# Front with four resident adaLN blocks, unmodulated transposes beside them, in-place modulation by two engines, and gate blocks from step 75

**Trace summary.** One profiled execution on the slowest core, in us unless ns is written; L12 is line 12 of the kernel. 1 busy time (PEld: TensorE's weight loads), 2 busy tenths in 40 slices (PEclk: granted clock), 3 DMA queues, 4 the chain that ended last, 5 costly groups with the idle time before them and its releaser, 6 DMA issues.

```text
span 2018.2 us, 29127 instructions
## 1 busy us (share of the span) xinstructions
PE 1847.9 (92%) x11204; PEld 1306.5 (65%) x11204; DVE 1372.5 (68%) x2793; ACT 531.5 (26%) x1179; POOL 662.7 (33%) x518
## 2 busy tenths in 40 slices
PE   5699989965998989999999979989999999998998
PEld 2366756312888876699888868978865555543443
DVE  2380753665454434779999998998879988965642
ACT  1401231333232211111101025544444444400000
POOL 0000000000000000036545666657767777754510
PEclk8899889987898889999999989989999999998999
DMA  9121110522000006048999999989999999999973
GB/s 387 54 73 53 32 32 11 193 99 105 3 3 2 2 35 259 22 173 312 372 328 365 341 361 358 375 310 391 380 398 408 405 405 394 408 409 409 407 262 132
DMA packets 126697, 477.66 MB, mean 237 GB/s; under 512 B 14288, under 2 KB 15184, under 8 KB 123488
## 3 DMA queue, kind: packets, MB, share of 16 engines
q0 software_dynamic: 73728, 268.47, 34.8%
q1 hardware_dynamic: 52832, 207.34, 27.4%
HBM read 469.45 MB, written 6.31 MB: 236 GB/s over the span
## 4 chain that ended last, share of the span: by engine, by line
PE 46%; DVE 26%; DMA 9%; POOL 8%; ACT 5%; issue 5%; SPq 1%; DVEq 0%; ACTq 0%; POOLq 0%
PE psum L379 46%; POOL arena L1488 8%; DMA arena<-in_peer_u,idxG 6%; DVE arena L2082 4%; DVE arena L2096 4%; DVE arena L1616 1%; DMA arena<-in_peer_v 1%; DVE arena L1816 1%; DMA arena<-in_pos 1%; DVE arena L2011 1%; ACT arena L1130 1%; DVE arena L2007 1%; DVE arena L2014 1%; DVE arena L1817 1%; DMA arena<-in_peer_ut 1%
## 5 line engine op out<-in xcount | busy, mean ns | idle before, releaser
L379 PE MATMUL psum<-arena 64*64 64x64 f32 (+7 forms) x10986 | 1821.6, 341 | 155.9 <-DVEq L1510 42.3
L379 PEld LDWEIGHTS psum<-arena 128*128 128x128 f32 (+3 forms) x10986 | 1281.6, 179 | 689.4 <-issue 485.5
L1488 POOL DMA_INDIRECT arena<-in_peer_u,idxG x256 | 310.0, 1211 | 992.0 <-DVEq L1510 885.1
L1488 POOL DMA_INDIRECT arena<-in_peer_v,idxG x256 | 352.2, 1376 | 274.8 <-DVE arena L2096 235.0
L2096 DVE SCALAR_TENSOR_TENSOR arena<-arena 128x1024 f32<-128x1024 f32 x254 | 324.9, 1279 | 52.9 <-DMA arena<-in_peer_v,idxG 49.0
L2082 DVE CUSTOM_DVE_ANT_0 arena<-arena 128x1024 f32<-128x1024 f32 x256 | 312.8, 1222 | 67.1 <-DMA arena<-in_peer_u,idxG 65.6
L1410 ACT ACTIVATE arena<-iota,arena 128x128 f32<-128x128 f32 x512 | 162.5, 388 | 112.5 <-PE psum L379 112.3
L1402 ACT ACTIVATE arena<-psum 128x512 f32<-128x512 f32 x64 | 38.2, 597 | 343.6 <-PE psum L379 325.0
L1415 ACT ACTIVATE arena<-arena 128x512 f32<-128x512 f32 x128 | 92.4, 722 | 4.2
L1816 DVE COPY_PREDICATED arena<-levels,psum 128x256 f32<-128x256 uint8 x60 | 26.7, 445 | 78.9 <-PE psum L379 77.1
L2039 DVE TENSOR_TENSOR arena<-iota,arena 128x256 f32<-128x256 f32 x128 | 54.0, 422 | 17.2 <-PE psum L379 17.0
(11 more groups left out here) (219 smaller groups left out, 834.6 us busy)
## 6 DMA issues: line engine op xcount, KB each, us to landing
arena<-in_peer_ut SPq DMA_DIRECT2D x128, 512.0 KB, 6.7
arena<-in_peer_v SPq DMA_DIRECT2D x128, 512.0 KB, 6.7
arena<-in_ada_w SPq DMA_DIRECT2D x16, 1024.0 KB, 5.4
arena<-in_w_in SPq DMA_DIRECT2D x25, 512.0 KB, 3.5
arena<-in_ada_w SPq DMA_DIRECT2D x4, 2048.0 KB, 12.9
arena<-in_wq SPq DMA_DIRECT2D x16, 512.0 KB, 15.4
h_scratch<-arena SPq DMA_DIRECT2D x8, 512.0 KB, 8.0
arena<-in_peer_u,idxG POOLq DMA_INDIRECT x256, 8.0
```

The lines of the kernel that those rows point to most:

```text
L379: return pe.matmul(o, l, r, start=start, stop=stop, **k)
L1488: e.indirect_dma_start(rows_in[row % ROWS_IN], None, table, bass.IndirectOffsetOnAxis(ap=idxG[:, tile, c:c + 1], axis=0))\
```

**Timings so far.**

| | before |
|---|---|
| median of 3 runs | 2011.02 us (2006.74 to 2028.92) |
| the profiled execution | 2020.01 us, span 2018.2 us |
| TensorE (PE) busy | 1847.9 us, 92% |
| VectorE (DVE) busy | 1372.5 us, 68% |
| ScalarE (ACT) busy | 531.5 us, 26% |
| GpSimd (POOL) busy | 662.7 us, 33% |
| moved by DMA | 477.66 MB, mean 237 GB/s |

**Task.**

```python
h = x + sincos_2d(SEQ)
m  = (silu(c) @ ada_w + ada_b).reshape(1, 6, 1, 1024)       # adaLN: shift, scale, gate, twice
mc = (silu(c_ctx) @ ada_w + ada_b).reshape(6, 1, 1024)
pl = modulate(rmsnorm(h, norm_mix_g), m[:, 0], m[:, 1]) @ w_in       # modulate: h * (1 + scale) + shift
pc = modulate(rmsnorm(ctx, norm_mix_g), mc[0], mc[1]) @ w_in
y  = concat(conformer(pl_a), chunk_mlp(pl_b), mamba2(pl_c, pc_c), rwkv7(pl_d, pc_d))
h  = h + m[:, 2] * (y @ w_out)
f  = modulate(rmsnorm(h, norm_ffn_g), m[:, 3], m[:, 4])
# PEER, per token and 8 heads: top 16 of 128x128 product keys, gate = softmax(top)
act = gelu(u_tab[idx] . f) * gate
h  = h + m[:, 5] * sum(act * v_tab[idx])
out = rmsnorm(h, final_g)
```

**Patch.** All four adaLN blocks have areas of their own, are loaded among the token tiles, and one wait of a DMA for a free slot is gone. Transposes of unmodulated rows stand between the adaLN products on TensorE. VectorE evicts the first half of each transposed tile and ScalarE the second; then each modulates its half of XT in place, latents first, and the first projection tile waits for one k slice at a time. The adaLN bias comes as 16 columns instead of 1 MB of broadcast rows. Only pad edges are cleared, h is saved after the first four projection weights are issued, and small parameters are waited for later. In the expert stage gate operations start at step 75 instead of 77 and come in twos at every sixth step up to 111, with no skipped step before 130 (before: 112); ScalarE's GELUs of gathered dots are placed later.

```diff
@@ -49 +49 @@
...
 QUERY_ORDER = (0, 1, 2, 3)
-GATES_FROM = 77
+GATES_FROM = 75
 
@@ -62 +62 @@
...
 
-EXPS_AT = {7: 2, 20: 3, 43: 1}
+EXPS_AT = {7: 2, 20: 3, 48: 1}
 SCORE_DOTS_AT = {(2, 3): 0}
-DOTS_AT = {0: 1, 12: 2, 23: 3, 33: 4, 40: 5, 47: 6, 54: 7, 60: 8}
-GATE_DOTS_AT = {7: 9, 20: 10, 34: 11, 47: 12, 60: 13}
+DOTS_AT = {0: 1, 12: 2, 23: 3, 34: 4, 42: 5, 51: 6, 59: 7}
+GATE_DOTS_AT = {5: 8, 18: 9, 31: 10, 45: 11, 58: 12}
 
@@ -87 +87 @@
...
 _last = {}
-_count = {"ada_slot0": 32, "ada_slot1": 32, "w_slot3": 96, "x4": 32, "x5": 32}
+_count = {"ada_slot0": 16, "ada_slot1": 16, "w_slot3": 96, "x4": 32, "x5": 32}
 _area_sem = {119: "ada_slot0", 111: "ada_slot1", 103: "w_slot3", 95: "x4", 87: "x5", 159: "w_slot3", 167: "x5"}
@@ -99 +99 @@
...
                   ("mup", 9), ("mun", 9), ("w0", 4), ("a0", 4), ("kk", 2), ("ka", 2), ("rk", 2),
-                  ("gng", 2), ("gnb", 2), ("cng", 2)):
+                  ("gng", 2), ("gnb", 2), ("cng", 2), ("modb", 16)):
     COLS[_name] = (_n, _c)
@@ -180 +180 @@
...
         Xst = [at(k, D) for k in (48, 52, 56, 60, 64, 68)]
-        Pst = [at(k, D) for k in (72, 76, 80, 154)]
+        Pst = [at(k, D) for k in (72, 76, 80, 159)]
         XN = [at(179 + 4 * i, D) for i in range(2)]
-        sqs = at(158, D)
+        sqs = at(5, D)
         levels_f = at(163, 2 * LEVELS, Q)
-        adaA = [at(32, KT, 512), at(127, KT, 512)]
-        silA = at(146, KT, P)
+        adaA = [at(kb, KT, 512) for kb in (32, 127, 13, 143)]
+        ada_sem = ("ada_slot0", "ada_slot1", "ada_in2", "ada_in3")
+        silA = at(166, KT, P)
         modA = at(171, 4, 512)
@@ -381 +382 @@
...
 
-            pe.wait_ge(sem("consts"), 16)
-            pe.wait_ge(sem("sil_a"), 1)
-            for n in range(4):
+            def ada_columns(n):
                 b = take(pe, f"adaA{n}", n % 2)
-                pe.wait_ge(sem(f"ada_slot{n % 2}"), 16 * (n // 2 + 1))
+                pe.wait_ge(sem(ada_sem[n]), 16)
                 for k in range(KT):
-                    last = mm(bank(b), silA[:, k, :], adaA[n % 2][:, k, :], k == 0, k == KT - 1)
+                    last = mm(bank(b), silA[:, k, :], adaA[n][:, k, :], k == 0, k == KT - 1)
                 give(last, b)
-            for n in range(4):
-                b = take(pe, f"mc{n}", 2 + n)
+            def mod_columns(n):
+                b = take(pe, f"mc{n}", 6 + n % 2)
                 pe.wait_ge(sem("mod_a"), n + 1)
...
 
-            for g in range(NTILE):
+            def transposed_x(g):
                 pe.wait_ge(sem("xn"), g + 1)
                 for q in range(2):
-                    b = take(pe, f"xt{g}{q}", (2 * g + q) % 8)
+                    b = take(pe, f"xt{g}{q}", 2 + (2 * g + q) % 4)
                     for j in range(4):
...
 
+            pe.wait_ge(sem("sil_a"), 1)
+            ada_columns(0)
+            pe.wait_ge(sem("consts"), 16)
+            transposed_x(0)
+            transposed_x(1)
+            ada_columns(1)
+            mod_columns(0)
+            transposed_x(2)
+            ada_columns(2)
+            mod_columns(1)
+            transposed_x(3)
+            ada_columns(3)
+            mod_columns(2)
+            transposed_x(4)
+            transposed_x(5)
+            mod_columns(3)
 
@@ -518 +537 @@
...
 
-            pe.wait_ge(sem("xt_ready"), 2 * NTILE)
-            pe.wait_ge(sem("params"), 16 * 8)
             for j, (_, part) in enumerate(COL_TILES):
+                if j == DT_AFTER - 5:
+                    pe.wait_ge(sem("xt_dve"), KT)
+                    pe.wait_ge(sem("xt_act"), KT)
+                    pe.wait_ge(sem("params"), 16 * 10)
                 w = wring[j % 4]
@@ -531 +552 @@
...
                     for k in range(KT):
+                        if j == 0:
+                            pe.wait_ge(sem("xt_dve" if k < KT // 2 else "xt_act"), k % (KT // 2) + 1)
                         last = mm(bank(b), w[:, k, :], XT[:, k, CTX:], k == 0, k == KT - 1)
@@ -857 +880 @@
...
 
-            pe.wait_ge(sem("keys"), 32)
+            pe.wait_ge(sem("params"), 16 * 10)
             mixed_out(1, 1, EARLY)
@@ -969 +992 @@
...
             ld(cols, A["cols"], "cols")
-            ld(Xst[0], A["ctx"][0:P, :], "x0")
-            ld(adaA[0], A["ada_w"][0], "ada_slot0")
-            ld(Xst[1], A["ctx"][P:2 * P, :], "x1")
-            ld(adaA[1], A["ada_w"][1], "ada_slot1")
-            ld(modA, A["adab_a"], "adab")
-            for g in range(2, NTILE):
+            ld(adaA[0], A["ada_w"][0], ada_sem[0])
+            for g in range(NCTX):
+                ld(Xst[g], A["ctx"][g * P:(g + 1) * P, :], "x_ctx")
+            for n in range(1, 4):
+                if n < 3:
+                    ld(Xst[n + 1], A["x"][(n - 1) * P:n * P, :], f"x{n + 1}")
+                    ld(Pst[n - 1], A["pos"][(n - 1) * P:n * P, :], f"x{n + 1}")
+                ld(adaA[n], A["ada_w"][n], ada_sem[n])
+            for g in range(4, NTILE):
                 ld(Xst[g], A["x"][(g - 2) * P:(g - 1) * P, :], f"x{g}")
                 ld(Pst[g - 2], A["pos"][(g - 2) * P:(g - 1) * P, :], f"x{g}")
-            for n in (2, 3):
-                b, k = use_of[f"adaA{n - 2}"]
-                sp.wait_ge(bank_full[b], k)
-                ld(adaA[n % 2], A["ada_w"][n], f"ada_slot{n % 2}")
+            ld(levels_f, A["levels"], "params")
             ld(rows, A["rows"], "params")
@@ -988 +1011 @@
...
             ld(g2s, A["g2"], "params")
-            ld(levels_f, A["levels"], "params")
-            ld(keysT[:, 0, :], A["k1T"], "keys")
-            ld(keysT[:, 1, :], A["k2T"], "keys")
-            for g in range(2, NTILE):
-                sp.wait_ge(sem("h_sum"), g - 1)
-                sp.dma_start(h_dram[(g - 2) * P:(g - 1) * P, :], Xst[g]).then_inc(sem("h_saved"), 16)
+            ld(keysT[:, 0, :], A["k1T"], "params")
+            ld(keysT[:, 1, :], A["k2T"], "params")
             for j in range(len(COL_TILES)):
+                if j == 4:
+                    for g in range(2, NTILE):
+                        sp.wait_ge(sem("h_sum"), g - 1)
+                        sp.dma_start(h_dram[(g - 2) * P:(g - 1) * P, :], Xst[g]).then_inc(sem("h_saved"), 16)
                 if j >= 4:
@@ -1111 +1134 @@
...
             e.wait_ge(sem("eps"), 5)
-            for g in range(NTILE):
+            def row_std(g):
                 if g < NCTX:
-                    e.wait_ge(sem(f"x{g}"), 16)
+                    e.wait_ge(sem("x_ctx"), 16 * NCTX)
                 else:
...
                 a.step(act(sqs, Xst[g], ACT.Square, accum_out=stat[:, g:g + 1]))
-            a.step(act(stat[:, 8:8 + NTILE], stat[:, 0:NTILE], ACT.Sqrt, scale=1.0 / D, bias=eps_c[:, 0:1]))
-            signal("x_std")
+                a.step(act(stat[:, 8 + g:9 + g], stat[:, g:g + 1], ACT.Sqrt, scale=1.0 / D, bias=eps_c[:, 0:1]))
+                signal("x_std")
+            def second_half(g):
+                b = full(e, f"xt{g}1")
+                a.step(act(XT[:, KT // 2:, g * P:(g + 1) * P], bank(b, 4, P), ACT.Copy))
+                free(b)
+            row_std(0)
+            row_std(1)
+            row_std(2)
+            second_half(0)
+            second_half(1)
+            for g in range(3, NTILE):
+                row_std(g)
+                second_half(g - 1)
+            second_half(NTILE - 1)
             e.wait_ge(sem("gcol"), 1)
-            for g in range(NTILE):
-                c = 1 if g < NCTX else 0
-                for q in range(2):
-                    b = full(e, f"xt{g}{q}")
-                    for j in range(4):
-                        k = 4 * q + j
-                        a.do(act(XT[:, k, g * P:(g + 1) * P], bank(b)[:, j * P:(j + 1) * P], ACT.Identity,
-                                 scale=gcol[:, k, c:c + 1], bias=modcol[:, k, c:c + 1]))
-                    a.sync()
-                    free(b)
-                    signal("xt_ready")
+            for c, sl in ((0, slice(CTX, TOK)), (1, slice(0, CTX))):
+                for k in range(KT // 2, KT):
+                    act(XT[:, k, sl], XT[:, k, sl], ACT.Identity, scale=gcol[:, k, c:c + 1],
+                        bias=modcol[:, k, c:c + 1]).then_inc(sem("xt_act"), 1)
 
@@ -1191 +1223 @@
...
             e.wait_ge(sem("pads"), 1)
-            e.wait_ge(sem("params"), 16 * 8)
+            e.wait_ge(sem("params"), 16 * 10)
+            e.wait_ge(sem("h_saved"), 16 * NLAT)
             for j, (_, part) in enumerate(COL_TILES):
@@ -1466 +1499 @@
...
                     gathered_dots(GATE_DOTS_AT[n])
-            for n in range(14, 16):
+            for n in range(13, 16):
                 gathered_dots(n)
@@ -1543 +1576 @@
...
             signal("sil_a")
-            for g in range(NCTX, NTILE):
+            def normed(g):
+                if g >= 2:
+                    full(e, f"xt{g - 2}1")
+                e.wait_ge(sem("x_std"), g + 1)
+                v.step(e.reciprocal(stat[:, 8 + g:9 + g], stat[:, 8 + g:9 + g]))
+                v.step(ts(XN[g % 2], Xst[g], stat[:, 8 + g:9 + g], None, ALU.mult))
```

(78 more changed lines are left out.)

**Outcome.** Faster: a run takes 2.8% less time than it did.

| | before | after |
|---|---|---|
| median | 2016.44 us (2006.74 to 2028.92, 4 runs) | 1959.48 us (1955.38 to 1963.41, 4 runs) |
| profiled execution, span | 2020.01, 2018.2 us | 1956.76, 1955.0 us |
| granted clock, mean of the span | 0.948 | 0.966 |

The ratio of the times is 0.9722, 95% interval 0.9683 to 0.9761: 2.8% or 57 us faster.

The account below looks back on a forecast made before the run. TensorE's order was taken to set both changed places, the front and the expert stage's gates. From 2011 us, 27 us for the front and 20 us for the gates came off: 1964 us, range 1943 to 1990.

Parts of the forecast that it names:

- The front's chain of work, with the projection from about 51 us: Front: block 0 at about 11.5 us, four adaLN blocks 32.2 us, 2 us for last columns, gains, first slices; projection about 51.
- Loads do not undo it: Front: the 14.2 MB now ahead of the last token tile land near 40 us, before TensorE wants it.
- 27 us from the front at the end: Front to kernel end: 26 us of earlier projection, with 1 to 3 us more, reach the end as 27 us.
- The 1 to 3 us more for a shorter idle stretch: Before the first projection tile: a shorter idle stretch adds 1 to 3 us to the front's 26 us.
- 20 us from the gates, 25 less 5: Expert stage: gates take some 25 us of TensorE's waits; part may return as late v blocks, so 20 us is taken.
- The first term: Expert stage: earlier and denser gates take most of TensorE's 28.5 us wait for gate products, some 25 us.
- 10.9 us as the first wait with its lower clock: Expert stage: TensorE's first wait for gate products, with its lower clock, costs 10.9 us of 40 at clock 0.86.
- Part comes back as v blocks that land late: Expert stage: part of the gates' 25 us may return as v blocks landing late, so 20 us is taken.
- Gathered rows fall behind by one group of 16, and have 60 us to spare: Expert stage: gathered rows fall behind TensorE by about one group of 16, with some 60 us to spare at the end.
- The rival: Expert stage: VectorE stalls on gate blocks, gathered rows end last, some 50 us later; about 2015 us; within 1% 0.04, slower 0.02.
- Density and start of the gates, taken as one: Expert stage: earlier and denser gates together should take most of TensorE's 28.5 us wait, some 25 us.

**Why the prediction was right, and where its terms were off.**

The main cause of the 57 us is an earlier start of the input projection, on which everything behind it hangs: with the new front alone the kernel took 1981.64 us instead of 2013.45, 31.8 us less, and with only the projection weights held back, so that the projection began 22.8 us later, 28 us of the changed kernel's gain were gone. The second cause is the schedule of the gate operations, which alone gave 19.0 us (1994.46 us), as TensorE waits less for gate products.

The prediction's sum was a gain of 47 us; measured were 57. That the time itself, 1959.48 us, came within 5 us of the predicted 1964 is in part luck, as the kernel before took 2016.44 us beside the changed one and not the 2011.02 us that the sum started from.

- *The front's chain of work, with the projection from about 51 us.* Right: 50.81 us instead of 77.58. The first adaLN block began at 11.94 us where 11.5 was said, the four took 30.5 us where 32.2 was said, and the transposes, columns, gains and first modulated slices among and behind them took 8.4 us where 7 was said, so small misses cancelled. What moved the start is mostly the order of the work: ScalarE's twelve modulating evictions, 20.4 us of chain before, are gone from it, and TensorE transposes between the adaLN products. With two slots put back for the adaLN weights the projection began at 56.65 us, so the two new areas are worth 5.8 us and the rest 21 us. The old hole of 9.3 us for a slot was not worth its length: with two slots and the new order it was 3.82 us, as transposes fill the time.
- *Loads do not undo it.* Right: the third token tile with positions was there at 36.7 us, the fourth by 42.3 us, and the last adaLN block followed its neighbours without a wait.
- *27 us from the front at the end.* Measured 31.8 us, with an interval of some 7 us either way. The start passed on its 26.8 us. The 1 to 3 us more for a shorter idle stretch ahead of the first projection tile did not show: from the projection's start to ScalarE's first eviction of the RWKV part it took 458.6 and 458.7 us in the two kernels with the old front and 459.3 to 461.3 us in the six with the new one. A piece that the prediction did not have lies later: the last 56 matmuls of the RWKV part took 12.03 and 12.18 us with the old front, at a granted clock of 0.50, and 6.43 or 6.44 us in all six kernels with the new one. 26.8 and 5.6 us make 32.4, close to the 31.8 measured. Why the clock fell there stays open: the 5.6 us did not come back when the projection was held to 73.6 us, so the start alone does not set it, but two kernels with the old front are few.
- *20 us from the gates, 25 less 5.* Right: 19.0 us with the gates alone on the old front, 22.2 us on the new one (1981.64 to 1959.48). The first term too was right, 25.8 us of the u blocks on the old front and 24.9 us on the new one, but it is made up otherwise than the prediction had it. Of 28.5 us of waits for gate products in the whole expert stage, 10.1 us stayed. In the u blocks some 17 us of waits went, and with them the clock's falls to 0.86, 0.87 and 0.91 in windows of 40 us; the other 8 us are put to these falls, by subtraction. The prediction read 10.9 us as the first wait with its lower clock; that is the idle time of that window alone, and the lower clock came on top. The Trainium skill says in "TensorE: Matmul & The Clock Gate", Part 1, that the gate has two rates and is set by how busy the engine has been; the trace agrees in that every such window also has 4 to 11 us of idle time. The 10 us at 0.50 in the RWKV part have none, but come behind a wait of 1.35 us.
- *Part comes back as v blocks that land late.* This step failed in its reason, and its size came by luck. The stretch up to VectorE's first use of a sum grew by the 5 us forecast (5.1), but TensorE's one wait for a v block was 8.9 us before and after. Some 1.6 us of the 5.1 are VectorE, which came to the sums that much late. For the other 3.5 the trace has a clock of 0.83 in the window 1520 to 1540 us beside 2.2 us of idle time; with the new gates on the old front, where the stretch grew by 6.4 us, the waits for gate products there were 9.5 us instead of 5.1. No run takes this apart further.
- *Gathered rows fall behind by one group of 16, and have 60 us to spare.* Right, and closer than the prediction made it sound. The last row was taken up 60.9 us before VectorE's first use of TensorE's sums, and 8.5 us before it after the change, of which some 8 us are VectorE's own work. The 52.4 us between are an estimated 13 rows, at the mean pace of 4 us (254 rows in 1006 us). VectorE's idle time there went from 52.57 us to nothing. The rival, a VectorE that waits for gate blocks until the rows end last, came true in its first half: those waits rose from 8.0 to 30.5 us. It cost next to nothing because the slack was just large enough: VectorE came 1.6 us late to the first sum, and the span ended 8.0 us after TensorE's last matmul instead of 7.6.
- *Density and start of the gates, taken as one.* They work together. Started at step 77 but doubled, the kernel took 1967.48 us, 8 us over the changed one; started at 75 but single, 1989.70 us, no better than with the old schedule whole (1981.64 us). Part of the second result is the places of ScalarE's GELUs, set for later rows: one of them held VectorE for 9.9 us, and 8.2 us of TensorE's waits followed. How large that part is was not measured.

**What to carry to other kernels.**

Read a serial front by what the first large consumer waits for, and move scale and shift behind the transposes if they depend on something that comes later; an early start passes to the end in full when every later stage is chained to it, as here, where 22.8 us of delay at the projection took 27 to 28 us at the end. Where two engines hand each other blocks, the total of waits moves from one to the other: let the one with slack at the end do the waiting, and check how much slack that is, because here it is now used up and a further gain on TensorE would need the gathered rows to be quicker as well. A table of places for one engine's side work belongs to one pace of the others, and has to be changed together with it.

**What the runs showed of the hardware.**

Short waits cost more than their length on TensorE. In the stage of the u blocks, 17.5 us more of waits for gate products (21.9 instead of 4.4, both on the new front) went with 24.9 us more of time, and over eight kernels the stage rose with its waits from 508.0 us (4.5) to 540.1 us (23.4). An adaLN block of sixteen matmuls took 8.80 us after 3.82 us of idle time and 7.03 us without it.

The same 56 matmuls of 128x64 took 12.03 and 12.18 us at a granted clock of 0.50, after 1.35 and 1.36 us of idle time, and 6.43 or 6.44 us in six other kernels, after 1.07 us. TensorE was busy throughout the window of 10 us that shows 0.50 in the kernel before; the wait of 1.35 us lies just ahead of it.

The kernel before scattered by 21 us in nine runs (1999.36 to 2020.32), and its times follow the mean granted clock: 1999.36 us at 0.961, 2020.32 us at 0.950. The changed kernel scattered by 8 us in four runs at 0.965 to 0.967.

In the stage of the v blocks the DMA engines moved 392 to 410 GB/s in every window of 40 us from 1440 us on, for some 480 us. The Trainium skill, "HBM Reference", Specifications (TRN2), says that a core that streams alone gets well above its share of about 358 GB/s; the trace agrees.
